# A decoder layer on eight cores: the second phase's tile of two blocks is moved from the end to the front

### Which function is being tuned?

```python
for l in range(DEPTH):   # D_MODEL 1024, D_FF 2816, BATCH 4, SEQ 8192
    h = modulate(x, sh1, sc1)
    y = swiglu(h, ffn1_w_gate[l], ffn1_w_up[l], ffn1_w_down[l])
    x = layer_norm(ALPHA * x + 0.5 * g1[:, None, :] * y, ln1_g[l], ln1_b[l])
    h = modulate(x, sh2, sc2)
    y = token_mix(h, w_in[l], attn_sinks[l], pool_w_mix[l], pool_scale[l], w_out[l])
    x = layer_norm(ALPHA * x + g2[:, None, :] * y, ln2_g[l], ln2_b[l])
    h = modulate(x, sh3, sc3)
    y = swiglu(h, ffn2_w_gate[l], ffn2_w_up[l], ffn2_w_down[l])
    x = layer_norm(ALPHA * x + 0.5 * g3[:, None, :] * y, ln3_g[l], ln3_b[l])
```

### What was edited?

The 32 blocks are cut into 2 + 10 x 3 and no longer into 10 x 3 + 2. The semaphores for the last stores are taken for three blocks and no longer for two. Everything else, the weave too, follows from the list.

```diff
-        m_tiles = [[3 * i + 1, 3 * i + 2, 3 * i + 3] for i in range(10)] + [[31, 32]]
+        m_tiles = [[1, 2]] + [[3 * i, 3 * i + 1, 3 * i + 2] for i in range(1, 11)]
...
-        last_lands = {(gb, h): gst.free[2 * (gb - 31) + h].land for gb in (31, 32) for h in range(2)}
+        last_lands = {(gb, h): gst.free[2 * (gb - 30) + h].land for gb in (30, 31, 32) for h in range(2)}
```

### What does the profiler show before the change?

How to read it: one execution, slowest core, us unless ns; L and a number is a source line. 1 busy time by engine, 2 the same in 40 slices (tenths; PEclk the granted TensorE clock), 3 DMA queues, 4 the chain that set the end, 5 groups by cost and what they waited for, 6 DMA issues and landing times.

```text
span 2265.2 us, 39347 instructions; the slowest of 8 cores (2258.4 to 2265.2 us)
## 1 busy us (share of the span) xinstructions
PE 2192.1 (97%) x13096; PEld 1228.3 (54%) x13200; DVE 1448.7 (64%) x2935; ACT 635.3 (28%) x1457; POOL 197.5 (9%) x217
## 2 busy tenths in 40 slices
PE   1999999999999999999999999999999999999998
PEld 1554555555555556645555555555555555555555
DVE  5665555654655652377858685868586858686754
ACT  2521212212212122233333323332333232423111
POOL 0001210111000110001001010101010100010100
PEclk9999999999999999999999999999999999999999
DMA  9974899887446532054677466756675666566666
GB/s 299 333 264 150 178 177 205 200 183 176 138 135 202 174 111 75 10 178 146 234 193 237 167 227 191 241 164 233 185 245 174 218 201 226 170 219 193 211 205 233
DMA packets 206533, 436.07 MB, mean 193 GB/s; under 512 B 110720, under 2 KB 132992, under 8 KB 184832
## 3 DMA queue, kind: packets, MB, share of 16 engines
q1 hardware_dynamic: 171344, 417.64, 58.4%
q0 software_dynamic: 33696, 14.62, 5.6%
q10 hardware_dynamic: 1296, 1.29, 0.2%
HBM read 385.33 MB, written 56.10 MB: 195 GB/s over the span
## 4 chain that ended last, share of the span: by engine, by line
PE 92%; DMA 4%; SPq 2%; DVE 1%; issue 1%; ACT 0%; DVEq 0%; POOL 0%; ACTq 0%; POOLq 0%
PE ps L1741 27%; PE ps L532 26%; PE ps L1776 13%; PE ps L708 11%; PE ps L1390 3%; PE ps L1366 2%; PE ps L1539 2%; PE ps L1536 2%; DMA t_arena<-ffn_w_gu 2%; PE ps L683 1%; DMA scr_x<-t_arena 1%; SPq L755 1%; PE ps L1504 1%; PE ps L1476 1%; PE ps L1377 1%
## 5 line engine op out<-in xcount | busy, mean ns | idle before, releaser
L532 PE MATMUL ps<-t_arena 128*128 128x384 bf16 x3872 | 637.4, 327 | 23.3 <-ACT t_arena L389 18.3
L1741 PE MATMUL ps<-t_arena 128*128 128x384 bf16 (+1 forms) x3872 | 625.0, 322 | 0.0
L532 PEld LDWEIGHTS ps<-t_arena 128*128 128x128 bf16 x3872 | 378.1, 98 | 278.9 <-issue 30.2
L1741 PEld LDWEIGHTS ps<-t_arena 128*128 128x128 bf16 x3872 | 375.8, 98 | 232.5 <-issue 3.4
L339 POOL TENSOR_TENSOR t_stt<-t_stt,t_mhalf 128x1 f32<-128x1 f32 x193 | 177.0, 918 | 2008.9 <-DVE t_stt L630 1018.2
L1776 PE MATMUL ps<-t_arena 128*128 128x512 bf16 x1362 | 305.9, 379 | 6.1 <-issue 2.2
L550 DVE TENSOR_TENSOR t_arena<-ps,t_sg 128x384 bf16<-128x384 f32 x242 | 134.5, 556 | 267.8 <-PE ps L532 267.2
L708 PE MATMUL ps<-t_arena 128*128 128x512 bf16 x1289 | 285.9, 379 | 2.6 <-DVE t_arena L613 0.9
L541 ACT ACTIVATE t_sg<-ps 128x384 bf16<-128x384 f32 x242 | 118.2, 489 | 540.0 <-PE ps L532 536.5
L613 DVE TENSOR_TENSOR t_arena<-ps,t_arena 128x512 f32<-128x512 f32 x194 | 132.6, 688 | 179.9 <-PE ps L708 69.2
L1691 ACT ACTIVATE t_arena<-ps 128x384 f32<-128x384 f32 (+1 forms) x242 | 116.4, 481 | 454.7 <-PE ps L1741 453.3
(11 more groups left out here) (98 smaller groups left out, 1395.3 us busy)
## 6 DMA issues: line engine op xcount, KB each, us to landing
t_arena<-scr_gu SPq DMA_DIRECT2D x121, 1024.0 KB, 7.1
t_arena<-scr_d SPq DMA_DIRECT2D x44, 1024.0 KB, 5.9
t_arena<-w_ada_t SPq DMA_DIRECT2D x72, 512.0 KB, 9.6
t_arena<-x_c SPq DMA_DIRECT2D x66, 512.0 KB, 7.4
t_arena<-scr_x SPq DMA_DIRECT2D x65, 512.0 KB, 6.7
t_arena<-ffn_w_gu SPq DMA_DIRECT2D x44, 512.0 KB, 15.0
t_arena<-ffn_w_down SPq DMA_DIRECT2D x44, 512.0 KB, 5.9
scr_x<-t_arena SPq DMA_DIRECT2D x33, 512.0 KB, 3.1
```

What stands on the lines that cost most here:

```text
L532: ins = pe.matmul(bk.f[:, 0:384], lhsT=w[:, kc, which, s2 * 128:(s2 + 1) * 128], rhs=hT.ap[:, kc, 0:384], start=(kc == 0), stop=(kc == 7))
L1741: ins = pe.matmul(bk.f[:, 0:T], lhsT=wv[:, kc, gu, s2 * 128:(s2 + 1) * 128], rhs=hTs[0].ap[:, kc, 0:T], start=(kc == 0), stop=(kc == 7))
```

### How fast was the old version?

| | |
|---|---|
| median of three runs | 2271.22 us |
| profiled execution | 2266.82 us, span 2265.2 us |
| TensorE (PE) busy | 2192.1 us, 97% |
| VectorE (DVE) busy | 1448.7 us, 64% |
| ScalarE (ACT) busy | 635.3 us, 28% |
| DMA over the span | 195 GB/s |
| chain that ended last | PE 92%, DMA 4% |

### Did it help?

Change in run time: +0.42%.

The changed kernel is slower by a little: 2280.16 us against 2271.22 us, ratio 1.0042 with a 95% interval of 1.0032 to 1.0053. Measured once more, later, it gave 2282.84 us and 1.0054 (1.0041 to 1.0066). The time lies outside the predicted range.

What follows compares the result with a forecast made beforehand. TensorE was taken to bound the kernel, so only idle time at the second phase's two ends could move: 2271 - 6 (end) + 3 (start) = 2268 us, range 2261 to 2275.

Steps and rivals of the forecast that it cites:

- 5.7 us are lost: Last tile's end: down pass takes 25.1 us, its 88 matmuls need 19.4; 5.7 us lost waiting for down weights, wait goes.
- The weight stream at the start: First tile, second phase: DMA already full, a megabyte wanted every 3.5 us from an empty ring; net put at 3 us lost.
- one layer norm less: Start of second phase: a shorter first tile has one layer norm less ahead of its start; no separate size.
- The rival of the prediction: First tile waits for weights and attention of three blocks, loses about 12 us, ends at 2277 us; no separate chance given.

### Why was the prediction wrong?

The prediction was 2268 us, the kernel before less 6 us at the end and plus 3 us at the start. It took 2280.16 us against 2271.22 us, a ratio of 1.0042.

The main cause is that TensorE runs dry at the start of the second phase. With a two-block first tile it is idle 11.1 us (mean of eight cores) between 1060 and 1180 us, against 1.4 us before. This has two separate parts. The larger is that the short down pass ends before the next tiles' inputs are prepared: 5.3 + 0.8 + 0.7 + 0.3 = 7.1 us, the same on every core within 0.2 us. The smaller is waits for weights, 0 to 5.2 us from core to core, 3.8 in the mean. With half of the first tile's weights left out and the order kept, the kernel took 2275.04 us (ratio 1.0001) and kept just the first part; with two preparations moved from DMA transposes to TensorE it took 2275.77 us (1.0006) and kept just the second; with both edits it took 2268.22 us (0.9966) and idled 0.2 us there. The same two edits in the kernel before changed nothing beyond the noise (1.0005, 0.9996 to 1.0015).

Point by point:

- **"5.7 us are lost" at the old end: wrong by a reading.** In the kernel before, the chain of waits showed one piece of 12.18 us on the transfer of down weights, and the prediction took all the time from that piece's start, less the down matmuls, as idle. But a piece of the chain is the time since what was waited for was issued. The timeline shows that TensorE went on with gate and up matmuls until 2236 us, and that its waits were 0.47, 1.04 and 0.59 us. What the change won at the end is these 2.1 us, and they did go. The 6.1 us of idle time in the row of the down matmuls, which seemed to confirm the reading, covered the whole phase, and named only 2.1 us of transfers.
- **The weight stream at the start, "3 us lost": right in kind and, partly by luck, near in size.** The DMA was called full there, and a megabyte wanted every 3.5 us. From 1060 to 1170 us the slowest core moved 32.01 MB after against 25.56 before, and the waits for weights came to 3.8 us in the mean of the cores. But the 3 us were put and not worked out. And the 2.0 us that TensorE lost there in the kernel before, which the prediction set beside the full DMA, were no waits for weights: they are waits of 0.8, 0.8 and 0.3 us for VectorE and ScalarE, ahead of the first gate and up matmul at 1066.32 us.
- **What the prediction put at nothing** is the end of the first tile, and this is the step that failed most: it cost 7.1 us of idle time. The prediction asked what a shorter tile needs before it starts ("one layer norm less") and how its weights arrive, not what has to be ready when it is over. Before, the first tile's down pass had 132 matmuls with the next projection woven into it. Now it has 88, 19.2 us, and behind them the order on TensorE holds only work whose input is still in preparation. VectorE's order puts that modulation behind the sum and the layer norm of the last down matmuls: it starts at 1145.82 us, 5 us after TensorE stopped. It isn't the transposes ahead of it: with half of the first tile's weights left out they landed 15.7 us before the modulation began (on the slowest core), and TensorE's wait stayed at 5.33 us. The planner adds 9 us to the estimated landing of these transposes when it places the modulation (`hT.land, (tag, nb - 1), 9.0`), which fits the late place; no run changed that alone. The rival of the prediction named a wait for "attention of three blocks"; it was right that something of the next tiles would be missing, but it was the modulated input and not attention; that its 12 us lost was near the size is luck.
- **The clock.** After the hole of 5.3 us the granted clock over 1140 to 1160 us reads 0.83 on the slowest core, part of that stretch at 1.2 GHz and the rest at 2.4, and the 32 projection matmuls took 8.04 us instead of the 5.36 us they took before: 2.7 us more (1.4 to 2.8 us over the cores, 2.2 in the mean). On five of the eight cores the 32 gate and up matmuls behind the longest wait for weights were slower too, 5.2 to 6.5 us against 3.65 elsewhere: 1.3 us in the mean of all cores. The Trainium skill, in "TensorE: Matmul & The Clock Gate", section "What's actually happening", says that the throttled state is the default and activity releases it; the trace agrees in so far as the slower matmuls stand just behind the holes, and from 1160 to 2260 us, where no such hole is, the granted clock reads 1.00.

The new sum: -2.1 us at the end, +9.7 us of idle time at the start, and 2.2 + 1.3 us of slower matmuls behind the holes make about 11 us; 8.9 was measured, and 9.7 in the later measurement. The kernel before has slower matmuls of this kind too, 0.5 us in the mean, at its first gate and up matmuls. The sum is of means over cores and the time is that of the slowest, so its closeness is partly luck. Two things stay open. That an earlier place of the modulation on VectorE alone would close the 5.3 us was read from the order and not tried: moving the transposes to TensorE lays out all orders anew. And the changed kernel with both edits, which leaves out half of its first tile's weights, is some 8 us faster than the one before by its ratio. The old end gives 2.1 us of that; between 960 and 1180 us TensorE's idle time falls from 3.0 to 0.8 us in the mean of the cores, which is another 2.1; the rest is unexplained.

The Trainium skill, in "PSUM — Partial Sum Buffer", section "Engine vs sequencer instructions", says that the queues of ScalarE, VectorE and GpSimd are strictly first in, first out. The trace agrees: VectorE reached the modulation only behind that layer norm, and the wait was 5.32 or 5.33 us on all eight cores, whether a core had lost 0 or 5.2 us to weights.

With the two-block tile in the middle of the phase, with full buffers, TensorE waited 3.5 us behind it and for no weights; the ratio was 1.0017 with an interval from 0.9994 to 1.0039. So in both places that were tried the short tile leaves a hole before the next one; the start doubles it and adds the waits for weights.

### What carries over to other kernels?

In a pipelined kernel an odd, short tile can cost where something follows it: its matmuls are the cover under which the next tiles are prepared and the next weights arrive. So look at the end of the short tile as well as at its start, and ask what stands next in TensorE's order, which engine makes its input, and behind what else that engine's order puts it. Read idle time from the timeline and the waits; a piece of the chain on a transfer may have had a busy engine beside it.

### What was not expected of the hardware?

The waits for weights differed from core to core in one and the same program. In the changed kernel's profile two cores began the first tile's gate and up pass at 1060.13 and 1061.44 us; from 1060 to 1170 us the one moved 32.97 MB and waited 3.6 us for weights, the other moved 34.53 MB and waited for none. Which of the two follows from the other isn't shown, as a core that doesn't wait also asks for its next weights sooner. The waits that follow from the order were equal on all cores to 0.02 us, but for one of 0.94 us against 0.78. As the time is that of the slowest core, waits of the first kind can cost more than their mean.
